# Gate steps of the delta-net stage of a two-layer hybrid decoder laid out anew

## What was changed

The table of `gate_plan` is written anew, the steps are no longer cut off at tile borders, and three spots are new ('s_new', 's_oT', 'dw'). The total stays 384 steps a layer. Worked out from the two tables, the steps at each group of spots are:

| spots | before | after |
|---|---|---|
| att, snew | 32 + 16 | 32 + 16 |
| l2 (8) | 44 | 48 |
| spT, s_new | 4, none | 6, 4 |
| prep (4) | 16 | 16 |
| inv (5) | 43 | 80 |
| chunks 0 to 3 | 160 | 104 |
| chunk 4 up to kc, with s_oT | 25 | 29 |
| dsin (8) | 44 | 16 |
| dw | none | 6 |
| dsout (8) | 0 | 27 |

On ScalarE the copies of the 'snew' spot also move behind the first two squares of the L2 norm.

```diff
--- before.py
+++ after.py
@@ -225,27 +225,27 @@
 def gate_plan():
 
     spots = [(('att', i), 2) for i in range(18)]
-    spots += [('snew', 16)] + [(('l2', t), 6) for t in range(8)] + [('spT', 8)]
-    spots += [(('prep', c), 4) for c in range(4)] + [(('inv', i), 11) for i in range(5)]
+    spots += [('snew', 16)] + [(('l2', t), 6) for t in range(8)] + [('spT', 6), ('s_new', 4)]
+    spots += [(('prep', c), 4) for c in range(4)] + [(('inv', i), 16) for i in range(5)]
     for c in range(5):
-        spots.append((('start', c), 8))
+        if c == 4:
+            spots.append(('s_oT', 4))
+        spots.append((('start', c), 6 if c < 4 else 10))
         for s in levels_of(c):
-            spots += [(('Y', c, s), 4), (('T', c, s), 4)]
-        spots.append((('kc', c), 4))
+            spots += [(('Y', c, s), 2 if c < 4 else 3), (('T', c, s), 2 if c < 4 else 3)]
+        spots.append((('kc', c), 3))
         if c < 4:
-            spots.append((('end', c), 7))
-    spots += [(('dsin', b), 6) for b in range(DB)] + [(('dsout', b), 6) for b in range(DB)]
-    steps, done, k, tile = {}, {}, 0, 0
+            spots.append((('end', c), 5))
+    spots += [(('dsin', b), 2) for b in range(DB)] + [('dw', 6)] + [(('dsout', b), 4) for b in range(DB)]
+    steps, done, made = {}, {}, 0
     for key, n in spots:
-        limit = 2 if key[0] == 'att' else len(GATES)
-        n = min(n, 2 * KD - k) if tile < limit else 0
-        steps[key], k = n, k + n
-        if k == 2 * KD:
-            k, tile = 0, tile + 1
-        done[key] = 2 * tile + k // KD
+        limit = 4 * KD if key[0] == 'att' else 2 * KD * len(GATES)
+        steps[key] = min(n, limit - made)
+        made += steps[key]
+        done[key] = made // KD
         if key == ('att', 17):
-            assert (tile, k) == (2, 0), (tile, k)
-    assert tile == len(GATES), (tile, k)
+            assert made == 4 * KD, made
+    assert made == 2 * KD * len(GATES), made
     return steps, done
 
 
@@ -1371,6 +1371,7 @@
             hs = slice(h * NS, h * NS + NS)
             mm = pe.matmul(X[1].ap[hs, 0:P], g.s_pT[0:NS, NPG, hs], g.s_v[:, h * P:h * P + P], start=True, stop=True)
         mm.then_inc(X[1].filled, 1)
+        gates('s_new')
         pe.wait_ge(PJ[0].drained, PJ[0].claim('so'))
 
         def value_page(i):
@@ -1421,6 +1422,7 @@
                 pe.wait_ge(vec_out.sem, vec_out.at('s_o'))
                 for i in range(2):
                     turn(X[i], ('s_oT', i), P, P, [g.s_o[i][:, j * P:j * P + P] for j in range(4)], P)
+                gates('s_oT')
             cs, n = chunk_of(c)
             if c == 4:
                 early(c)
@@ -1531,6 +1533,7 @@
                                        skip_group_check=True)
                     mm.then_inc(pe_out.sem, pe_out.next(('ds', b)))
                     gates(('dsin', b))
+                gates('dw')
                 pe.wait_ge(X[2].drained, X[2].at(('dw', c)))
                 for h in range(H):
                     mm = pe.matmul(y[h * n:h * n + n, 0:P], qk[0:n, h * n:h * n + n], g.d_w[0:n, h * P:h * P + P],
@@ -1998,7 +2001,6 @@
         silu_of(10)
         silu_of(11)
         log_exp_tables()
-        gates('snew')
 
         def l2_square(t):
             if t >= 2:
@@ -2006,6 +2008,7 @@
             act(g.l2_sq[t % 2], g.qkv[:, t, :], ACT.Square).then_inc(act_out.sem, act_out.next(('l2sq', t)))
         l2_square(0)
         l2_square(1)
+        gates('snew')
         for t in range(0, 8, 2):
             if t == 2:
                 ac.wait_ge(vec_out.sem, vec_out.at('s_nmax'))
```

## The program it belongs to

```python
def _layer(x, pos, dn_conv0, dn_s0, ret_s0, ffn_conv0, attend, ...):
    u = _rms(x, norm_mix)
    (dn_qkv, ..., gate) = _split_cols(jnp.einsum('bld,dc->blc', u, w_in))
    ...
    o_a, dn_s_new = _chunked_recurrence(q, k, heads(v, DN_HEADS), g, beta, dn_s0)   # gated delta-net
    ...
    br = jnp.einsum('blnc,ncd->blnd', br, w_branch)
    gates = jax.nn.sigmoid(gate.reshape(B, L, N_BRANCH, D_MODEL))
    h = x + jnp.einsum('bld,de->ble', jnp.sum(gates * br, axis=2), w_o)

def _chunked_recurrence(q, k, v, g, beta, s0):
    ...
        a = m + jnp.eye(C, dtype=F32)            # unit lower-triangular, inverted in each chunk
        sol = lax.linalg.triangular_solve(a, rhs, left_side=True, lower=True, unit_diagonal=True)
    def step(s, xs):
        u_c, kcum_c, qd, kd, qk_c, gt = xs
        w = u_c if kcum_c is None else u_c - jnp.einsum('bhck,bhkv->bhcv', kcum_c, s)
        o = jnp.einsum('bhck,bhkv->bhcv', qd, s) + jnp.einsum('bhij,bhjv->bhiv', qk_c, w)
        s = s * gt + jnp.einsum('bhck,bhcv->bhkv', kd, w)
        return s, o
```

## Baseline

| what | value |
|---|---|
| time, median of 3 | 2798.6 us |
| profiled execution: its span (an own time beside it is not given) | 2807.6 us |
| TensorE matmul busy | 2630.4 us, 94% of the span |
| VectorE, ScalarE, GpSimd busy | 53%, 40%, 29% |
| chain that ended last: TensorE, VectorE, ScalarE, DMA | 78%, 12%, 4%, 3% |
| stage of layer 0 from the inverses' tail to the last state update | about 612 to 862 us of the span |
| the same of layer 1 | about 1996 to 2246 us |
| distance of one 'dsin' round to the next (timeline) | 3.03 us (808.00 to 811.03) |
| loads of retention states, 8 of the same size as a delta-net state (chain of waits) | 3.6 to 5.4 us each |
| eight matmuls of one state update, 838.46 us (chain of waits) | 2.07 us |
| kc copy on ScalarE to end of the product on VectorE behind it (timeline) | 707.62 to 709.00 us |

### Its profile

One profiled execution on the slowest core, in us unless ns is written; L12 is line 12 of the kernel. 1 busy time (PEld: TensorE's weight loads), 2 busy tenths in 40 slices (PEclk: granted clock), 3 DMA queues, 4 the chain that ended last, 5 costly groups with the idle time before them and its releaser, 6 DMA issues.

```text
span 2807.6 us, 53041 instructions
## 1 busy us (share of the span) xinstructions
PE 2630.4 (94%) x21242; PEld 2446.9 (87%) x21242; DVE 1485.1 (53%) x2221; ACT 1132.2 (40%) x2221; POOL 825.5 (29%) x378
## 2 busy tenths in 40 slices
PE   6999989997999989999979999999799898999999
PEld 5888978787989989999978889887798798999998
DVE  4496757642325756346336847674423366561662
ACT  4532444441224445345444324445222253552553
POOL 2231312221112434444333213122211143444442
PEclk8999999999998999999989989999999798999999
DMA  6333225446635422332333233353565463224222
GB/s 195 90 105 95 92 92 171 127 154 175 211 94 190 149 73 81 84 99 77 103 87 91 68 87 107 113 171 98 177 197 158 129 217 91 66 72 112 79 74 75
DMA packets 386595, 331.98 MB, mean 118 GB/s; under 512 B 54462, under 2 KB 326560, under 8 KB 385838
## 3 DMA queue, kind: packets, MB, share of 16 engines
q10 hardware_dynamic: 261076, 186.25, 22.2%
q1 hardware_dynamic: 125274, 142.34, 16.9%
HBM read 283.46 MB, written 45.07 MB: 117 GB/s over the span
## 4 chain that ended last, share of the span: by engine, by line
PE 78%; DVE 12%; ACT 4%; DMA 3%; issue 2%; SPq 1%; POOL 0%; ACTq 0%; DVEq 0%
PE big L966 52%; PE aux L1036 4%; PE big L958 3%; PE big L960 3%; PE big L959 2%; DVE mx L2291 2%; PE aux L1323 2%; DVE sel L2293 1%; PE big L1382 1%; PE aux L1545 1%; DMA r_sin<-in_state_ret 1%; PE aux L1468 1%; PE aux L1448 1%; DVE s_pT L2293 1%; PE big L1300 1%
## 5 line engine op out<-in xcount | busy, mean ns | idle before, releaser
L920 POOL TENSOR_TENSOR w_lo<-w_raw,w_hi 128x1024 fp32r<-128x1024 f32 (+3 forms) x358 | 803.8, 2245 | 1911.3 <-ACT w_hi L1615 1911.3
L966 PE MATMUL big<-uhi,w_hi 128*128 128x272 f32 x3168 | 698.3, 302 | 41.5 <-DVE ulo L2264 16.4
L966 PE MATMUL big<-uhi,w_lo 128*128 128x272 f32 x3168 | 665.7, 292 | 0.0
L966 PE MATMUL big<-ulo,w_hi 128*128 128x272 f32 x3168 | 663.2, 291 | 0.0
L966 PEld LDWEIGHTS big<-uhi,w_hi 128*128 128x128 f32 x3168 | 506.0, 192 | 101.6 <-issue 73.8
L966 PEld LDWEIGHTS big<-ulo,w_hi 128*128 128x128 f32 x3168 | 507.5, 192 | 0.0
L966 PEld LDWEIGHTS big<-uhi,w_lo 128*128 128x128 f32 x3168 | 505.3, 193 | 0.0
L1615 ACT ACTIVATE w_hi<-w_raw 128x1024 fp32r<-128x1024 f32 (+3 forms) x358 | 341.8, 955 | 269.8 <-PE big L966 210.6
L958 PE MATMUL big<-uhi,w_hi 128*128 128x272 f32 x768 | 245.0, 319 | 1.8 <-ACT gate_out L1615 1.8
L960 PE MATMUL big<-uhi,w_lo 128*128 128x272 f32 x768 | 226.7, 295 | 0.0
L959 PE MATMUL big<-ulo,w_hi 128*128 128x272 f32 x768 | 226.2, 295 | 0.0
(11 more groups left out here) (389 smaller groups left out, 3999.8 us busy)
## 6 DMA issues: line engine op xcount, KB each, us to landing
w_raw<-in_w_in ACTq DMA_DIRECT2D x68, 1024.0 KB, 5.7
w_raw<-in_w_up ACTq DMA_DIRECT2D x88, 512.0 KB, 5.1
kpage<-in_cache_k SPq DMA_DIRECT2D x128, 256.0 KB, 2.7
w_raw<-in_w_down ACTq DMA_DIRECT2D x32, 704.0 KB, 4.6
d_conv<-in_cache_v SPq DMA_DIRECT2D x64, 256.0 KB, 3.0
d_pad<-in_cache_v SPq DMA_DIRECT2D x64, 256.0 KB, 3.2
scratch_g<-gate_out ACTq DMA_DIRECT2D x48, 272.0 KB, 2.6
sig<-scratch_g SPq DMA_DIRECT2D x48, 272.0 KB, 3.4
```

The costliest lines, as they stand in the source:

```text
L920: po.tensor_tensor(split_view(lo, t), tile_of(t), split_view(hi, t).bitcast(F32), ALU.subtract).then_inc(w_lo.sem, w_lo.next(t))
L966: mm = pe.matmul(out[:, half, 0:HT], w, x[:, half * HT:half * HT + HT], start=first, stop=last)
```

## Expected

The prediction took TensorE, busy 94% of the span, to bound the kernel. Its terms, -12, -3, -2, -9, +3.5 and +6 us, summed to about -16 us a layer, -32 us for two: 2767 us, range 2748 to 2792 us.

## On the chip

The kernel now needs 1.7% less time.

| | before | after |
|---|---|---|
| median | 2799.64 us (4 runs, 2798.35 to 2800.89) | 2752.01 us (4 runs, 2747.06 to 2756.21) |
| ratio to before | 1 | 0.9825, 95% interval 0.9803 to 0.9847 |
| profiled span | 2807.6 us | 2746.4 us |
| mean granted clock of TensorE | 0.955 | 0.975 |

The kernel became 47.6 us faster.

What follows compares the result with a forecast made beforehand.

Steps and rivals of the forecast that it cites:

- The updates: State updates: 27 steps cost their 10 us, given back elsewhere, and the updates run at full clock; -9 us a layer.
- the wait for w: Ahead of the state updates: six steps fill TensorE's 2.6 us wait for the copies of w; -2 us a layer.
- The inverses: Block inverses: 37 added steps cover the 13.1 us wait, -12 us, and less work at half clock, -3 us.
- new waits in the chunks: Chunks: the product behind the kc copy lands later than three steps cover, with some page waits; +3.5 us a layer.
- The state reads: 'dsin' rounds: shrink to about 1.5 us while loads need 2 to 2.7 us a round; +6 us a layer.
- The feared way to the other side: Waits in 'dsin' rounds keep the updates at half clock, each of 27 steps costs 0.8 us; about 2806 us.

## Afterwards

### Why the prediction was right or wrong

**The main cause.** More than half of the gain comes from the state updates, through TensorE's clock. Before, the updates ran at a granted clock of 0.50 (1.2 GHz; 0.54 in layer 1) for 29 us a layer, and the eight matmuls of one update took 2.07 us. With 27 gate steps among them the clock is 0.94, an update takes 1.15 us, and the stage lasts 28.3 us while 10.3 us of gate work has moved into it. With these 27 steps and the 6 new ones ahead of the product with w all moved back to the state reads the kernel took 2778.5 us, against 2752.0 us with the change and 2799.6 us before: 26.5 of 47.6 us. With only the 27 moved back it took 2769.9 us, with only the 6 moved back 2751.4 us; so the steps among the updates do it. The 6 matter only where the 27 are gone: without both, TensorE waits 2.6 us a layer for w again. That the clock and not the place of the steps sets the price shows in one execution with 24 useless steps a layer among the updates: the same work took 28.9 us at clock 0.82 in one layer and 38.5 us at 0.60 in the other.

**The direction and the range were right.** I forecast 2767 us, 2748 to 2792, and the time was 2752.0 us. The gain was half as large again as forecast, 48 and not 32 us. That the time lies in the range, 4 us from its lower end, owes something to luck: the terms were off on both sides, by stage as follows.

**The updates: right in mechanism, a little small.** I counted -9 us a layer for the updates; at equal work the stage gained 11.2 us in layer 0 and 11.3 us in layer 1. The stated reason, a full clock under which eight matmuls take 1 us and not 2, is what the trace shows. The reason given for another 2 us, that six steps fill the wait for w, was wrong: the wait is gone, but with the six steps moved away it stayed gone (2751.4 us in all, the product 0.41 us behind the last gate matmul). It had come from ScalarE, which before copied a finished gate half tile and converted a weight tile ahead of the copy of w; the new table finishes no half tile there.

**The inverses: wrong as a source of gain.** I counted -15 us a layer, 12 for the covered wait and 3 for the clock behind it, and only +3.5 us for new waits in the chunks. The wait of 13.1 us was indeed covered (none is left), but its filling was taken from the chunks, where idle time rose from 4.9 to 12.0 us. With 37 steps put back from the inverses into the chunks the kernel took 2753.2 us, no difference from 2752.0 us: idle time of TensorE from preparations to chunks' end was 13.3 us against 12.3 us, only in another place. The step that failed is taking steps out of the chunks as nearly free. They had been covering page loads (waits for pages 2.7 us before, 6.8 us after, 1.3 us with the 37 steps back) and the copies and products between dependent matmuls: idle time in the chunks rose by 7.1 us, twice the 3.5 us counted.

**What the preparations and chunks gained all the same.** At equal work this stretch gained 8.8 and 7.7 us a layer, where I had counted 11.5. The kernel with 43 steps at the inverses, as before, gained as much, so the steps at the inverses did not bring it. Both traces show less idle time there than before (18.0 us before; 12.3 and 13.3 us) and less half clock: the clock in preparations and inverses was 0.90 before, 1.00 with the change, 0.94 with the steps at the inverses as before. In the trace of before, half clock follows not only the wait for the inverted blocks but also a wait of 2.0 us ahead of the first preparation (in layer 0 alone, at about 590 to 595 us) and one of 1.3 us at the start of chunk 4 (in both layers, at about 792 to 795 us in layer 0). Both waits and both stretches are gone in the two other traces, where new steps stand just ahead of either place. With these steps alone taken out no kernel was run, so their share was not isolated.

**The state reads: mis-sized.** I counted +6 us a layer for waits on state loads, from loads of another state that took 3.6 to 5.4 us, and -2 us for the wait for w, which falls in the same stage: +4 us. Here the loads on the chain took 2.8 to 3.0 us in layer 0 and 2.6 to 3.6 us in layer 1, a round took 2.0 us, and at equal work the stage gained 0.9 and 0.3 us; less the 2.6 us of the wait for w, the rounds lost 1.7 and 2.3 us and not 6.

**A term left out: the L2 norms.** I counted nothing for the order of the copies on ScalarE. With that order alone put back the kernel took 2759.8 us, 7.8 us more, though single runs of the two overlap: the first square then stands behind two gate copies, a store and a weight conversion, and the first column sum on TensorE waits 2.6 us for it, at a lower mean clock. At equal work the stage gained 6.5 and 7.7 us a layer, of which the order explains 4.3 and 4.7 us in the traces.

**The feared way to the other side did not open.** I gave 2806 us for the case that idle rounds of state reads pull the clock down and it stays at half in the updates. The clock over the reads stayed at 1.00, and in the updates it fell only for a few microseconds (at about 823 us in layer 0, 2175 us in layer 1) and came back. With no steps among the updates it did fall, and stayed down to the end of the stage. With useless matmuls in their place, three steps a round, and the wait for w open, it fell at the entry in both layers and came back after some 9 us in one (28.9 us for the stage) and some 30 us in the other (38.5 us). So the danger is real; it did not show in the trace with four steps a round and no wait at the entry.

### What to carry to other kernels

Where a stage runs at half clock though its engine looks busy, independent dense matmuls moved into it can be free: look at the granted clock and at the duration of one repeated group, not at idle time alone. Before moving filler work into a long wait, ask what it covered where it was; a single large wait and many small ones may be the same idle time, and only putting the steps back shows it. In front of the first producer of a chain, and of a copy that a chain waits for, put nothing on its engine that can wait: gate copies on ScalarE stood ahead of the first square and of the copy of w, and each cost TensorE a wait of 2.6 us.

### What the runs showed of the hardware that was not expected

TensorE was busy 25.45 of 29.10 us in the updates without steps, and its clock still stayed at 0.50 to the end. In the kernel before it was busy without a break for 8 us of that stage, at half clock:

```profile
840.00:848.00 8.00, 8.00 (x25) 5.68 (x25) 4.43 (x12) 2.69 (x6) 0.00 (x0) 0.50 0.50 139
```

The matmuls there are of 32 rows (32x128) and square sums of 128x272 in turn. With four steps of 128x272 matmuls between them the clock was 0.94; with three useless steps, behind an open wait, it was 0.82 in one layer and 0.60 in the other. So the busy time of the profile does not tell whether the clock comes back. The Trainium skill, "TensorE: Matmul & The Clock Gate", section "What's actually happening", says that activity releases a default of half speed. These traces agree with it only in part: the clock did come back among the steps, but through the updates without steps it stayed at half for 29 us, with TensorE busy for 25.45 of them.

A second point is the spread. The seven runs of the kernel with useless matmuls fall in order of their mean granted clock, from 2770.0 us at 0.973 to 2792.7 us at 0.965, and so do the four of the changed kernel, from 2747.1 us at 0.976 to 2756.2 us at 0.973. So the runs of these two kernels differ by how long they have full clock. Where in the program they differ was not shown, since one trace of each kernel was read.
